# One layer on eight cores: slab 1 of the first SwiGLU by seven block products in place of fp32 matmuls, with VectorE, ScalarE and GpSimd in another order ahead of it

### What does this kernel compute?

```python
def swiglu(x, w_gate, w_up, w_down):
    return (jax.nn.silu(x @ w_gate) * (x @ w_up)) @ w_down

def hybrid_layer(x, ...):
    x = x + 0.5 * swiglu(rmsnorm(x, g_ffn1), w1_gate, w1_up, w1_down)   # the change acts here
    h = rmsnorm(x, g_mix)
    ...                                                                  # mixers, second SwiGLU
```

### What was edited?

- Only slab 0 is computed by three fp32 pairs. Slab 1 becomes seven block products like the others, ahead of slab 2; the order of its operands has P6 before P7.
- The first down projection moves from in front of slab 2 to behind its first two products (P1, P5), as the later ones have it.
- 1 MB of weights (slab 1 for the pairs) no longer comes between the first chunk of `x` and the other two; slab 1's weights come after them into the ring's raw buffer.
- The ring now starts with slab 1's blocks (P1, P5, P6, P2, P7), three of which are sums that GpSimd makes.
- GpSimd adds the squares of chunk 2, which VectorE did.
- ScalarE scales chunks 1 and 2 in halves around squares and roots, and rounds the five first blocks before it takes the root of chunk 2; VectorE normalises each chunk as soon as its 1/rms is there, and the three steps of a pair are spread between other work.

```diff
-T_ORDER = [(p_, h_) for p_ in (P1, P5, P7, P6, P2, P3, P4) for h_ in range(2)]
+T_ORDER = [(p_, h_) for p_ in (P1, P5, P6, P7, P2, P3, P4) for h_ in range(2)]
...
-BLOCKS = [("down", 0, b) for b in range(4)] + [("up", f, p) for f in (2, 3) for p in range(7)]
-for it_ in range(1, FFN_ITERS - 1):
+BLOCKS = [("up", 1, p) for p in range(7)]
+for it_ in range(FFN_ITERS - 1):
...
 # SyncE
             sp_.dma_start(x[:, 1], xT[1]).then_inc(x_in[1], 16)
             sp_.dma_start(x[:, 2], xT[2]).then_inc(x_in[2], 16)
-            down_slab(0)
+            up_slab(1)
             up_slab(2)
...
 # GpSimd
+            pool.wait_ge(halves_squared, 2 * NC)
+            for i in range(2):
+                n = KT // 2 >> i
+                if i == 1:
+                    pool.wait_ge(last_halves, 1)
+                pool.tensor_tensor(sq8[:, 2, 0:n], sq8[:, 2, 0:n], sq8[:, 2, n:2 * n], ALU.add).then_inc(last_halves, 1)
             for n in range(len(BLOCKS)):
...
 # TensorE
-            pair(0)
-            pair(1, 0)
-            pair(2, 1)
-            pair(3, 2)
-            pair(4)
-            pair(5)
-            down(0, 0, 24)
-            for f in (2, 3):
-                for p in range(7):
-                    product(f, p)
-            for it in range(1, LAST_IT):
+            pair(0, {})
+            pair(1, {0: 0, 7: 1})
+            pair(2, {2: 2})
+            for p in range(7):
+                product(1, p)
+            for it in range(LAST_IT):
                 f = 2 * it + 2
                 product(f, P1)
                 product(f, P5)
...
 # ScalarE
-            scaled(1)
+            scaled(1, 0, 4)
             squares_of_half(1, 0)
             squares_of_half(1, 1)
             root(0)
-            pair(0)
-            scaled(2)
+            scaled(1, 4, 8)
             squares_of_half(2, 0)
             squares_of_half(2, 1)
-            pair(1)
+            scaled(2, 0, 4)
             root(1)
+            scaled(2, 4, 8)
             for n in range(RING_SLOTS):
                 block_high(n)
-            pair(2)
             root(2)
-            pair(3)
+            pair_silu(0)
+            pair_high(0)
             t_high(P1, 0)
             t_high(P1, 1)
-            pair(4)
+            pair_silu(1)
             t_high(P5, 0)
+            pair_high(1)
             t_high(P5, 1)
...
 # VectorE
             invert(0)
-            pair(0)
-            add_half(2, 0)
-            add_half(2, 1)
-            pair(1)
+            factored(0, 0)
+            factored(0, 1)
             invert(1)
-            factored(0)
-            pair(2)
+            factored(1, 0)
+            factored(1, 1)
+            pair_scale(0)
             invert(2)
-            factored(1)
-            pair(3)
-            factored(2)
+            factored(2, 0)
+            pair_multiply(0)
+            factored(2, 1)
+            pair_low(0)
+            pair_scale(1)
             dve.wait_ge(bt_done, 2 * NC)
             t_low(P1, 0)
             t_sum(P5, 0)
-            pair(4)
+            pair_multiply(1)
             t_low(P1, 1)
             t_sum(P5, 1)
-            pair(5, lambda i: accumulate(0, i))
-            accumulates(0, 2, 4)
+            pair_low(1)
+            pair_scale(2)
             t_low(P5, 0)
-            accumulates(0, 4, 6)
             t_sum(P6, 0)
-            accumulates(0, 6, 8)
+            pair_multiply(2)
             t_low(P5, 1)
...
             t_sum(P4, 0)
             t_sum(P4, 1)
+            after_product(1, P6)
+            after_product(1, P2)
             for p in (P3, P4):
                 t_low(p, 0)
                 t_low(p, 1)
+            for p in (P7, P3, P4):
+                after_product(1, p)
```

More of the change, by code:

```diff
@@ L167 @@
 N_ACC = 3 * KT * FFN_ITERS
-def pair_of(q):
-    return q % 2, q // 2
 def raw_of(b):
@@ L184, in landed @@
     if b[0] == "up":
-        return b[1] // 2 if b[1] % 2 == 0 else b[1] - 1
-    return LAST_IT + 1 if b[1] == LAST_IT else 2 * b[1] + 1
+        return b[1] // 2 if b[1] % 2 == 0 else b[1]
+    return LAST_IT + 1 if b[1] == LAST_IT else 2 * b[1] + 2
 def down_order(it):
-    if it in (0, LAST_IT):
+    if it == LAST_IT:
         return [(c, d) for c in range(NC) for d in range(KT)]
@@ L196, in down_done @@
 def down_done(it, b):
-    return 24 * it + (16 + 2 * b + 2 if it in (0, LAST_IT) else 6 * b + 6)
+    return 24 * it + (16 + 2 * b + 2 if it == LAST_IT else 6 * b + 6)
 C_ONES, C_ID = 0, P
@@ L375, in program @@
         Bt = place("Bt", [P, 2, QUARTERS, 4, HALFW], F32, XO_AT)
-        w_first = [place(f"w_first{i}", [P, TILE16], F32, slot_at[8 + i]) for i in range(2)]
+        w_first = place("w_first", [P, TILE16], F32, slot_at[8])
         ring_at = [RING + 8 * SLAB, RING + 8 * SLAB + 8 * BLK, RING + 16 * SLAB, RING + 16 * SLAB + 8 * BLK, TROW]
@@ L496, in program @@
         x_in = [sem(f"x_in{c}") for c in range(NC)]
-        first_in = [sem(f"first_in{i}") for i in range(8)]
+        first_in = [sem(f"first_in{i}") for i in range(4)]
         xg_ready = sem("xg_ready")
@@ L514, in program @@
         last_hi = sem("last_hi")
+        last_halves = sem("last_halves")
         raw_in = [sem(f"raw_in{i}") for i in range(2)]
@@ L547, in landings @@
         def landings(s):
-            return 16 * (2 * LAST_IT + 1 + (s - S_KM) // 2 if s % 2 == S_KM % 2 else LAST_IT + 2 + (s - S_KM) // 2)
+            return 16 * (2 * LAST_IT + 2 + (s - S_KM) // 2 if s % 2 == S_KM % 2 else LAST_IT + 2 + (s - S_KM) // 2)
         def split_done(s):
@@ L564, in each @@
         def each(f, h):
-            return 2 * (f - 2) + h + 1
+            return 2 * (f - 1) + h + 1
         def silu_at(f, h, i):
-            return silu_done, 6 + 4 * (f - 2) + 2 * i + h + 1
+            return silu_done, NC + 4 * (f - 1) + 2 * i + h + 1
         def mul_at(f, h, i):
-            return mul_done, 6 + 4 * (f - 2) + 2 * (1 - i) + h + 1
+            return mul_done, NC + 4 * (f - 1) + 2 * (1 - i) + h + 1
         def acthi_at(f, h, i):
-            return acthi_done, 6 + 4 * (f - 2) + 2 * (1 - i) + h + 1
+            return acthi_done, NC + 4 * (f - 1) + 2 * (1 - i) + h + 1
         def source_of(n):
@@ L598, in flat_block @@
             return t[n % RING_SLOTS][:].rearrange("p k m -> p (k m)")
-        down_bank = lambda it, i: ((0, 1, 6, 7) if it == 0 else (6, 7, 2, 3) if it == LAST_IT else (6, 7, 4, 5))[i % 4]
+        down_bank = lambda it, i: ((6, 7, 2, 3) if it == LAST_IT else (6, 7, 4, 5))[i % 4]
         bank_a = lambda f, h: bank((2, 0)[f % 2] + h, HALFW)
@@ L627, in rstd_of, with gate_bank @@
             return rstd[:, m % 3, 0:norm_width(m)]
-        def gate_bank(q):
-            return 2 * (q % 3)
+        def gate_bank(c):
+            return 2 * c
         def norm_width(m):
@@ L681, in _ @@
             sp_.dma_start(con[:], cols).then_inc(con_in, 16)
[L682 to L687, removed]
+            for i in range(4):
+                quarter = slice(4 * P * i, 4 * P * (i + 1))
+                sp_.dma_start(x[:, 0, 2 * i:2 * i + 2], xT[0, :, 2 * i:2 * i + 2]).then_inc(x_first[i], 16)
+                sp_.dma_start(w_first[:, quarter], ffn1[0, :, quarter]).then_inc(first_in[i], 16)
             sp_.dma_start(x[:, 1], xT[1]).then_inc(x_in[1], 16)
             sp_.dma_start(x[:, 2], xT[2]).then_inc(x_in[2], 16)
-            down_slab(0)
+            up_slab(1)
             up_slab(2)
-            sp_.wait_ge(blk_ready, AT["down", 0, 3] + 1)
-            up_slab(3)
-            for it in range(1, LAST_IT + 1):
+            for it in range(LAST_IT + 1):
                 f = 2 * it + 2
                 if it < LAST_IT:
-                    sp_.wait_ge(blk_ready, AT["up", f - 2, P4] + 1)
-                    up_slab(f)
+                    if it > 0:
+                        sp_.wait_ge(blk_ready, AT["up", f - 2, P4] + 1)
+                        up_slab(f)
                     sp_.wait_ge(blk_ready, AT["up", f - 1, P4] + 1)
@@ L806, in block_sum @@
                 pool.wait_ge(raw_in[f % 2], 16 * landed(BLOCKS[n]))
-                if n > AT["up", 2, P5]:
+                if n > AT["up", 1, P5]:
                     pool.wait_ge(blk_summed, SUMS_BEFORE[n])
@@ L810, in block_sum @@
                     pool.wait_ge(blk_ready, AT["up", f, P5] + 1)
-                elif p != P7 and f > 2:
+                elif p != P7 and f > 1:
                     pool.wait_ge(blk_ready, AT["up", f - 1, P3 if p == P5 else P6] + 1)
@@ L897, in norm_sum @@
                 if m < 3:
-                    pe.wait_ge(halves_added, 2 * (m + 1))
+                    pe.wait_ge(*((halves_added, 2 * (m + 1)) if m < 2 else (last_halves, 2)))
                     for i in range(2):
@@ L912, in own_sum, with pair @@
                 pe.matmul(bank(7, OWN), ones, sq[:, (KT - 1) % 2, 0:OWN], start=False, stop=True).then_inc(sum_full, 1)
[L914 to L918, removed]
+            def pair(c, sums):
                 for k in range(KT):
[L920 to L925, removed]
```

(115 more changed lines are left out.)

### What did one profiled run look like?

One profiled execution on the slowest core, in us unless ns is written; L12 is line 12 of the kernel. 1 busy time (PEld: TensorE's weight loads), 2 busy tenths in 40 slices (PEclk: granted clock), 3 DMA queues, 4 the chain that ended last, 5 costly groups with the idle time before them and its releaser, 6 DMA issues.

```text
span 1187.4 us, 20990 instructions; the slowest of 8 cores (1181.4 to 1187.4 us)
## 1 busy us (share of the span) xinstructions
PE 1158.9 (98%) x8657; PEld 1109.6 (93%) x8657; DVE 530.4 (45%) x1091; ACT 352.1 (30%) x745; POOL 431.0 (36%) x323
## 2 busy tenths in 40 slices
PE   8799899999999999999999999999999999999997
PEld 5469899999999999999999999999988998799997
DVE  0679544444545444544444447930654222532211
ACT  4543323232232314131313236414123421320011
POOL 0236746455554545454546458621131000000000
PEclk9899999999999999999999999999999999999999
DMA  9010111101120110101212112222026883278864
GB/s 263 27 36 1 71 37 54 55 37 71 36 72 36 63 45 37 72 36 36 72 36 72 37 57 88 76 67 72 1 72 202 269 273 111 102 265 284 285 237 170
DMA packets 22109, 116.81 MB, mean 98 GB/s; under 512 B 2648, under 2 KB 7128, under 8 KB 9216
## 3 DMA queue, kind: packets, MB, share of 16 engines
q1 hardware_dynamic: 22016, 115.49, 29.2%
HBM read 112.03 MB, written 1.73 MB: 96 GB/s over the span
## 4 chain that ended last, share of the span: by engine, by line
PE 86%; DVE 6%; ACT 3%; DMA 3%; SPq 1%; issue 1%; DVEq 0%; ACTq 0%
PE ps L887 20%; PE ps L889 19%; PE ps L888 19%; PE ps L1122 16%; PE ps L1056 2%; PE ps L1058 2%; PE ps L1057 2%; DMA x<-xT 1%; DVE t_lo L1812 1%; DMA raw<-mixw 1%; PE ps L1161 1%; DVE Bt L1806 1%; DMA own_w<-ownw 1%; DVE rstd L1775 1%; ACT xg L1457 1%
## 5 line engine op out<-in xcount | busy, mean ns | idle before, releaser
L887 PE MATMUL ps<-t_hi,r_hi 128*128 128x258 f32 x1120 | 317.3, 283 | 3.0 <-DVE aS L1900 3.0
L888 PE MATMUL ps<-t_lo,r_hi 128*128 128x258 f32 x1120 | 316.8, 283 | 0.0
L889 PE MATMUL ps<-t_hi,r_lo 128*128 128x258 f32 x1120 | 316.5, 283 | 0.0
L825 POOL TENSOR_TENSOR r_lo<-raw,r_hi 128x512 fp32r<-128x512 f32 x124 | 164.2, 1325 | 234.3 <-ACT r_hi L1495 234.3
L887 PEld LDWEIGHTS ps<-t_hi,r_hi 128*128 128x128 f32 x1120 | 212.6, 190 | 3.2 <-issue 3.2
L888 PEld LDWEIGHTS ps<-t_lo,r_hi 128*128 128x128 f32 x1120 | 212.6, 190 | 0.0
L889 PEld LDWEIGHTS ps<-t_hi,r_lo 128*128 128x128 f32 x1120 | 212.2, 189 | 0.0
L1883 DVE SCALAR_TENSOR_TENSOR x<-ps,x 128x344 f32<-128x344 f32 x264 | 134.7, 515 | 138.3 <-PE ps L889 138.3
L887 PE MATMUL ps<-act_hi,r_hi 128*128 128x344 f32 x528 | 170.5, 323 | 4.4 <-DVE x L1883 4.1
L889 PE MATMUL ps<-act_hi,r_lo 128*128 128x344 f32 x528 | 170.2, 322 | 0.0
L888 PE MATMUL ps<-act_lo,r_hi 128*128 128x344 f32 x528 | 169.1, 320 | 0.0
(11 more groups left out here) (318 smaller groups left out, 1790.4 us busy)
## 6 DMA issues: line engine op xcount, KB each, us to landing
own_w<-ownw SPq DMA_DIRECT2D x55, 1024.0 KB, 6.2
raw<-ffn SPq DMA_DIRECT2D x31, 1024.0 KB, 5.8
raw<-mixw SPq DMA_DIRECT2D x9, 1024.0 KB, 6.3
x<-xT SPq DMA_DIRECT2D x2, 1376.0 KB, 14.7
w_first<-ffn SPq DMA_DIRECT2D x8, 256.0 KB, 9.3
x<-xT SPq DMA_DIRECT2D x4, 344.0 KB, 8.3
kc<-kc_in SPq DMA_DIRECT2D x1, 1152.0 KB, 13.3
vc<-vc_in SPq DMA_DIRECT2D x1, 1152.0 KB, 17.9
```

What stands on the lines that cost most here:

```text
L825: pool.tensor_tensor(flat_block(r_lo, n), source_of(n), flat_block(r_hi, n).bitcast(F32), ALU.subtract).then_inc(blk_ready, 1)
L887: pe.matmul(out, w_hi, x_hi, start=start, stop=False)
L888: pe.matmul(out, w_hi, x_lo, start=False, stop=False)
L889: return pe.matmul(out, w_lo, x_hi, start=False, stop=stop)
```

### What were the times without the change?

| what | us |
|---|---|
| median of three runs | 1191.33 |
| lowest and highest | 1190.63, 1193.27 |
| the profiled execution | 1189.22 |
| its span (slowest core; the others 1181.4 to 1186.6) | 1187.4 |
| TensorE busy in the span | 1158.9 |
| VectorE, ScalarE, GpSimd busy | 530.4, 352.1, 431.0 |
| longest waits of TensorE before 140 us: on ScalarE's root, on VectorE's accumulation, on VectorE's first sum of slab 2 | 7.0, 4.0, 3.0 |

### Did it help?

The kernel now needs 1.2% more time.

The change made the kernel slower: 1205.66 us (median of four, 1204.18 to 1206.08) against 1191.48 us before on the same chip, a ratio of 1.0116 (95% interval 1.0102 to 1.0130), or 14.2 us. The forecast was 1195.0 us, with a range that ended at 1201.0.

What follows compares the result with a forecast made beforehand. TensorE bounds nearly everywhere, but early competes with VectorE, which makes block operands. Input at 52 us, operands to 90, slab 1 to 93, then 20 + 23 us: 136 against 132, about 4 us lost; 1195.0 us, between 1186.0 and 1201.0.

Steps and rivals of the forecast that it cites:

- Eight us less work on TensorE, from pairs of fp32 matmuls turned into block products: TensorE, slab 1: three fp32 pairs (96 records, 28 us) go, 168 matmuls (20 us) come; 8 us gained if operands were ready.
- The normalised input at about 52 us: Front of the kernel: input normalised at about 52 us, against 74.5 before, with ScalarE's last root behind about 12 us of GpSimd work.
- From there 38 us to the last low part (28 us of work, 10 of disturbance), so 90 us: VectorE's operands: low parts, sums, pair steps about 28 us, plus 10 us for GpSimd beside it; last low part at 90 us.
- Slab 1 ends 3 us behind it, at 93: TensorE, end of slab 1: last low part ready at 90 us, slab 1 ended at 93 us.
- Then 43 us of slab 2 and down projection: TensorE after slab 1: slab 2 and the down projection take 20 + 23 us more.
- So 4 us lost, 136 against 132 for the end of slab 2: End of slab 2: 136 us after, 132 before; saved work turns into waiting, about 4 us lost; chance of slower 0.50.
- Nothing on the clock: TensorE's clock, whole kernel: the prediction had no term for it.
- The strongest way to the other side: VectorE's chain: GpSimd disturbs only 2 or 3 us, slab 1 ends at 85 us, time 1187 us; chance of faster 0.27.

### Why was the prediction wrong: the way was right, the chain was sized 4 us too short and the clock was not in the sum?

**The main cause.** The kernel after is 14.2 us slower, where about 4 were forecast, because TensorE stands waiting for VectorE, which makes the operands of the block products. Before, 23 us of down projection lay over that work; now slab 1's products come first and nothing lies over it. On a core at full clock TensorE waits 33.9 us before slab 3 instead of 16.4, has 8 us less to do, and reaches slab 3 9.0 us later (141.9 against 132.9 us). Over all executions, cores at full clock take 1194.7 us against 1184.2. The slowest core, which sets the time, runs at a granted clock of 0.81 for its first 170 us or so in both kernels, and there the cost is 11.3 us by the median of the cores and 12.3 by the slowest ones. With VectorE's and GpSimd's sums cut to a quarter, and nothing else touched, the chain was 7.6 us shorter and full-clock cores took 6.3 us less (those with 0.81 4.4 less); with a wait of ScalarE taken away as well they took 1184.2 us, no more than before, from four core records. Cores with 0.81 took 6.5 us less and stayed 4.8 above before.

**Step by step.**

- *Eight us less work on TensorE, from pairs of fp32 matmuls turned into block products.* Consistent on core 1: 17.5 us more waiting less 8 is 9.5, and slab 3 came 9.0 us later. But this price takes full clock for granted, and part of slab 1 ran at half clock behind a wait. On core 0 that took in most of its last product, and slab 3 came 11.9 us later.
- *The normalised input at about 52 us.* It was ready at 52.2. Its delay was the one named: ScalarE rounds weight blocks that are sums of GpSimd's before it takes the last root, and VectorE idled 5.1 us for that root. What the step did not see is how little this is worth by itself: with the hold taken away VectorE started 3.9 us sooner, and the spans fell by 2.5 us at full clock and 0.6 with 0.81, as GpSimd's work then ran beside VectorE's.
- *From there 38 us to the last low part (28 us of work, 10 of disturbance), so 90 us.* This step failed by size: it took 41.1 us. The twelve low parts took 24.0 us, not 14.7 (at 1.22 each), the six sums 9.5, not 7.4: 11.4 us of disturbance for my 10. And 2.4 us stood in no term: VectorE waited for ScalarE's high part of the P2 operand, which comes behind P7's and a weight block.
- *Slab 1 ends 3 us behind it, at 93.* It ended at 97.1 us, 3.8 behind: the last product waits for two more sums of VectorE, starts at 94.15 and has 24 matmuls.
- *Then 43 us of slab 2 and down projection.* 42.8 us on a core at full clock (from slab 2's first copy at 99.10 to slab 3's at 141.93). A core with 0.81 took 47.8. Before, the down projection lay beside VectorE's chain, and 0.81 brought slab 3 only 2.9 us later (136.1 against 133.2, medians of eight cores); now it lies behind the chain.
- *So 4 us lost, 136 against 132 for the end of slab 2.* Core 1 lost 9.0: after ended slab 2 at 139.9, 3.9 us past the 136, because slab 1 ended 4.1 us late, and core 1 of before ended it at 130.9. On core 7, from which the 132 was read, before ended it at 132.8.
- *Nothing on the clock.* Missing, and without a reason. Half clock behind a wait is told above. For about the first 170 us many cores run at a granted clock of 0.81: 18 of 32 core records of after, 94 of 184 of before, though none in the one profile of before. A core that has it takes 5.0 us longer in the kernel before and 5.8 in the kernel after, about 8 in two near copies of it. The cores come in pairs, and since the slowest of eight counts, one such pair sets the time, before as well as after. So 0.81 did not bring 14.2 us by being there; it raised the change's cost on the core that counts, from 10.5 us to 11.3 and up to 13.5.

**What is shown and what is not.** Within a group of cores of equal clock the change costs 10.5 to 11.3 us, up to 13.5 for two near copies of the kernel after (the old layout of slab 0's weights put back; the last root taken before the weight blocks). The slowest cores, with 0.81 in both kernels, lie 12.3 us apart, 14.1 for the near copies. What is left to 14.2 is as large as the difference between the medians of before on different occasions (1191.5 to 1193.4), and no run explains it further. That VectorE's chain makes the loss is shown for all of it at full clock, as far as four core records go, and for somewhat over half of it with 0.81 (6.5 of 11.3 us); the other 4.8 us there are open. I thought that the denser loads of slab 0's weights brought on the clock 0.81; with the old layout put back it stayed in all eight cores of the profile, with the new layout in the kernel before the time did not change (ratio 0.9997, 0.9976 to 1.0018), and the kernel before shows 0.81 itself in half of its core records. Whether this change makes it more frequent is open. It starts at about 13 us, long before the order of TensorE's work differs, so the stop and go behind 45 us does not bring it on.

The strongest way to the other side, that GpSimd disturbs VectorE by 2 or 3 us only, was not what happened: it was 11.4.

### What carries over to other kernels?

Work that an idle engine does while another is busy is free only as long as something lies over it: before a change takes fp32 work or a transfer off the front of the busy engine, add up the side engines' chain from its first input to its last operand, and take the larger of the two sums. In that chain, count each waiting point of every engine that it passes (here ScalarE's queue twice), and where two engines slow each other price their operations as if they took turns. A busy engine that stops and goes can also come back at half clock, so price the matmuls behind a wait with it. Where the slowest of several cores counts, compare cores at equal clock first.

### What did the runs show of the hardware?

- VectorE and GpSimd take turns on operations with two inputs in SBUF. Alone, a sum or low part of 1032 elements took 1.23 us and a GpSimd operation of 512 elements 1.28 us. Side by side two such sums took 4.55 us and the GpSimd operations 2.27 us each; one low part beside a GpSimd sum of 1032 elements (2.38 us) took 3.21. The Trainium skill, "SBUF — State Buffer", section "Who interferes with whom", says that a VectorE instruction with two SBUF inputs contends with a GpSimd instruction that reads SBUF; the trace agrees. A sum with one input in PSUM was not stretched: on core 1 the one at 130.13 us lay wholly beside a GpSimd operation (129.40 to 130.70) and took 0.43 us, as others did without one.
- A granted clock of 0.81 (outside half clock) came on two neighbouring cores together, for about 160 us from 13 us on, and then 1.00 for nearly all the rest under the same dense matmuls. The Trainium skill, "TensorE: Matmul & The Clock Gate", section "Seeing it yourself", tells of a peak-current limiter at 13/16 of the clock that takes a whole die and holds while the load lasts. The level agrees (13/16 is 0.81); the rest differs here, where cores 0 and 1 had full clock, but for the stretches at half clock, while 2 and 3 of the same die went to 0.81, and the clock came back with the load still on. The measurement decides.
- The clock 0.81 costs less than its ratio says: from slab 2's to slab 3's first copy a full-clock core took 42.8 us (99.10 to 141.93), core 5 at 0.81 took 47.8 us (99.25 to 147.07), 12% more, where the ratio of the clocks, 1 to 0.81, would give 23%.
- After a wait TensorE can be at half clock for a few us: behind 11.2 us of waiting twelve matmuls of a block product followed each other every 0.215 us (core 1, 54.73 us), where they otherwise take 0.12.
